# Two more weight slots in the expert stage, and the result stored in four parts

**Profile.** One profiled execution on the slowest core, in us unless ns is written; L12 is line 12 of the kernel. 1 busy time (PEld: TensorE's weight loads), 2 busy tenths in 40 slices (PEclk: granted clock), 3 DMA queues, 4 the chain that ended last, 5 costly groups with the idle time before them and its releaser, 6 DMA issues.

```text
span 1243.9 us, 20204 instructions
## 1 busy us (share of the span) xinstructions
PE 1138.2 (92%) x8575; PEld 863.4 (69%) x8575; DVE 750.1 (60%) x1209; ACT 302.1 (24%) x515; POOL 96.1 (8%) x88
## 2 busy tenths in 40 slices
PE   6999999998785779999999999899998888999997
PEld 5878857865343334996588888677778764888886
DVE  5678755442120114665787787677866557878774
ACT  5556233310010004333200000325345312000000
POOL 2011000000000000020000000000110551000000
PEclk9999999999897889999999999999999999999999
DMA  9650356189999999433856650334300428655500
GB/s 345 231 203 34 130 203 243 60 320 412 420 420 419 421 420 380 160 144 110 296 169 203 197 174 36 102 135 153 114 2 4 139 94 273 211 190 174 178 1 34
DMA packets 106641, 247.36 MB, mean 199 GB/s; under 512 B 7169, under 2 KB 61456, under 8 KB 94130
## 3 DMA queue, kind: packets, MB, share of 16 engines
q1 hardware_dynamic: 106356, 245.84, 53.8%
q0 software_dynamic: 144, 0.15, 0.0%
q10 hardware_dynamic: 46, 0.01, 0.0%
HBM read 244.93 MB, written 1.05 MB: 198 GB/s over the span
## 4 chain that ended last, share of the span: by engine, by line
PE 80%; DMA 8%; DVE 6%; SPq 2%; issue 2%; ACT 1%; POOL 0%; DVEq 0%
PE bank L494 17%; PE bank L496 16%; PE bank L495 16%; DMA arena<-expert_w_gate 8%; PE bank L352 7%; PE bank L1455 4%; PE bank L1470 2%; PE bank L2583 2%; SPq L307 1%; PE bank L2564 1%; PE bank L1507 1%; PE bank L2455 1%; DVE ring_w_rounded L540 1%; PE bank L1898 1%; PE bank L450 1%
## 5 line engine op out<-in xcount | busy, mean ns | idle before, releaser
L494 PE MATMUL bank<-work_rounded,work_rounded 128*128 128x512 f32 (+2 forms) x792 | 310.9, 393 | 11.1 <-DVE work_rounded L1832 5.2
L496 PE MATMUL bank<-work_rounded,work_rounded 128*128 128x512 f32 (+2 forms) x792 | 305.4, 386 | 0.0
L495 PE MATMUL bank<-ring_w_rounded,work_rounded 128*128 128x512 f32 (+2 forms) x704 | 272.2, 387 | 0.0
L494 PEld LDWEIGHTS bank<-work_rounded,work_rounded 128*128 128x128 f32 x792 | 148.7, 188 | 40.9 <-issue 8.2
L496 PEld LDWEIGHTS bank<-work_rounded,work_rounded 128*128 128x128 f32 x792 | 148.7, 188 | 28.0
L495 PEld LDWEIGHTS bank<-ring_w_rounded,work_rounded 128*128 128x128 f32 x704 | 132.9, 189 | 23.8 <-issue 0.7
L1349 ACT ACTIVATE arena<-bank 128x256 f32<-128x256 f32 x52 | 20.0, 384 | 419.3 <-PE bank L496 336.5
L1455 PE MATMUL bank<-arena 128*32 128x256 f32 x896 | 71.2, 441 | 40.8 <-DMA arena<-expert_w_gate 34.5
L1832 DVE TENSOR_TENSOR ring_w_rounded<-arena,work_rounded 128x1024 fp32r<-128x1024 f32 x84 | 102.9, 1225 | 2.9
L1831 DVE CAST work_rounded<-arena 128x1024 fp32r<-128x1024 f32 (+1 forms) x140 | 93.8, 670 | 0.3
L1455 PEld LDWEIGHTS bank<-arena 128*32 128x32 f32 x896 | 37.4, 126 | 72.8 <-issue 61.2
(11 more groups left out here) (431 smaller groups left out, 1631.9 us busy)
## 6 DMA issues: line engine op xcount, KB each, us to landing
arena<-expert_w_up SPq DMA_DIRECT2D x29, 1024.0 KB, 21.6
arena<-expert_w_down SPq DMA_DIRECT2D x28, 1024.0 KB, 26.0
arena<-expert_w_gate SPq DMA_DIRECT2D x27, 1024.0 KB, 16.8
arena<-ffn_w_gate SPq DMA_DIRECT2D x22, 1024.0 KB, 5.4
arena<-ffn_w_up SPq DMA_DIRECT2D x22, 1024.0 KB, 7.9
arena<-ffn_w_down SPq DMA_DIRECT2D x22, 1024.0 KB, 4.9
arena<-hy_w_in SPq DMA_DIRECT2D x12, 856.0 KB, 13.1
arena<-w_in SPq DMA_DIRECT2D x8, 1024.0 KB, 13.5
```

What stands on the lines that cost most here:

```text
L494: nc.tensor.matmul(out, lhsT[0], rhs[0], start=first, stop=False)
L495: nc.tensor.matmul(out, lhsT[0], rhs[1], start=False, stop=False)
L496: return nc.tensor.matmul(out, lhsT[1], rhs[0], start=False, stop=last)
```

**Old kernel.**

- three executions: 1247.03, 1249.56, 2323.17 us
- median: 1249.56 us
- the profiled execution's own time: 1245.68 us
- its span in the trace: 1243.9 us
- TensorE matmuls busy: 1138.2 us (92%)
- VectorE busy: 750.1 us (60%)
- ScalarE busy: 302.1 us (24%)
- read from HBM: 244.93 MB
- chain that ended last: PE 80%, DMA 8%, DVE 6%, SyncE's queue 2%

**Task.**

```python
def hierarchical_moe(h, w_group, b_group, w_expert, b_expert, w_gate, w_up, w_down):
    ...
        gate = (jax.nn.one_hot(g_sel, N_GROUPS, dtype=jnp.float32)[:, :, None]
                * local_w[:, None, :] * g_w[:, :, None]).reshape(S, N_EXPERTS)
        a = jnp.einsum('sd,edf->sef', hr, w_gate)
        u = jnp.einsum('sd,edf->sef', hr, w_up)
        act = jax.nn.silu(a) * u * gate[:, :, None].astype(hr.dtype)
        return jnp.einsum('sef,efd->sd', act, w_down)
...
def _swiglu(h, w_gate, w_up, w_down):
    return (jax.nn.silu(h @ w_gate) * (h @ w_up)) @ w_down
...
    for layer in range(DEPTH_2):
        ...
        x = x + y
        x = x + _swiglu(_rmsnorm(x, ffn_norm[layer]), ffn_w_gate[layer], ffn_w_up[layer], ffn_w_down[layer])
    return x
```

**Modification.** The constants are put in a new order, so that all that only later stages read lies together in three slots' room (with a pad), and slot 17 lies over the third. Slot 18 lies over the normalized, transposed activation of the router (`hT`), and its first transfer waits for the router's last logits. The branch for experts with more than 32 tokens, which read `hT`, makes it anew from `xn`. The later load of constants grows from 1.25 MB to 3 MB and the early one shrinks by as much as moved. Some semaphores are merged to make room for the new ones. In the last SwiGLU the second tile's first half is added as soon as its products are done, and each of the four sums is stored by itself.

```diff
+    late = ["decay", "pool", "sel", "rwmask", "rwcum", "rwcumx", "rwends", "eye2", "rwlev", "rwlevT", "tri"]
+    parts["pad"] = np.zeros((P, 3 * 2048 - sum(parts[k].shape[1] for k in late)))
...
-    for k, v in parts.items():
+    for k in ["ident", "cmask", "invf"] + late + ["pad", "ones", "strictP", "iota", "gidx"]:
+        v = parts[k]
...
-        SLOT, SLOTS, MORE = 2048, 8, 9
+        SLOT, SLOTS, MORE = 2048, 8, 11
+        TURNED_SLOT = 18
...
+            elif slots[0] < TURNED_SLOT:
+                name, base, at = "const", const, CONST["decay"][0] + (slots[0] - 15) * SLOT
             else:
-                name, base, at = "const", const, CONST["decay"][0] + (slots[0] - 15) * SLOT
+                name, base, at = "work", work, 0
...
+                    if slots[0] == TURNED_SLOT:
+                        late = ("logit.1",)
...
-        n_const1, n_const2 = CONST["decay"][1], CONST["sel"][1]
+        n_const1, n_late, n_const2 = CONST["decay"][1], CONST["tri"][1], CONST["ones"][0]
...
-            turn = itertools.cycle((15, 16, 0, 1, 2, 3, 8, 9, 10, 11, 12, 13, 14, 4, 5, 6, 7))
+            turn = itertools.cycle((15, 16, 17, 0, 1, 2, 3, 8, 9, 10, 11, 12, 13, 14, 4, 5, 6, 7, TURNED_SLOT))
...
                 for half in range(2):
+                    if half and i == T * n - 1:
+                        mm.then_inc(sem(f"first_half_{u}"), 1)
...
                 for t in range(T):
-                    dve.wait_ge(sem(f"down_{u}"), T * n - 1 + t)
+                    dve.wait_ge(sem(f"down_{u}"), T * n - 1)
                     for c in range(2):
-                        last = nc.vector.tensor_tensor(X[:, t, c * 512:(c + 1) * 512], X[:, t, c * 512:(c + 1) * 512],
-                                                       BANK[4 + 2 * t + c][:, :], ALU.add)
-                    last.then_inc(moved["Y4"] if t else sem(f"added_{u}"), 1)
+                        if t:
+                            dve.wait_ge(*((sem(f"down_{u}"), T * n) if c else (sem(f"first_half_{u}"), 1)))
+                        nc.vector.tensor_tensor(X[:, t, c * 512:(c + 1) * 512], X[:, t, c * 512:(c + 1) * 512],
+                                                BANK[4 + 2 * t + c][:, :], ALU.add) \
+                            .then_inc(moved["Y4"] if t and c else sem(f"added_{u}"), 1)
...
-            place("late_const", (15, 16), [(A["const_table"][:, n_const1:n_const2], const[:, n_const1:n_const2])])
+            place("late_const", (15, 16, 17), [(A["const_table"][:, n_const1:n_late], const[:, n_const1:n_late])])
...
+            for t in range(T):
+                for c in range(2):
+                    if t and c:
+                        await_moved(sp, "y_f1")
+                    else:
+                        sp.wait_ge(sem("added_f1"), 2 * t + c + 1)
+                    sp.dma_start(out[0, t * P:(t + 1) * P, c * 512:(c + 1) * 512], X[:, t, c * 512:(c + 1) * 512]) \
+                        .then_inc(sem("out"), 16)
             drained(sp, *[r for r in RINGS if not r.endswith("o")])
-            sp.dma_start(out[0].rearrange("(t p) d -> p t d", p=P), X[:, :, :]).then_inc(sem("out"), 16)
-            sp.wait_ge(sem("out"), 16)
+            sp.wait_ge(sem("out"), 64)
```

More of the change, by code:

```diff
@@ L165, in build @@
         BANK = [ctx.enter_context(nc.psum_tensor(f"bank{i}", [P, 512], F32)) for i in range(8)]
-        RINGS = {"D": BANK[0:4], "A": BANK[4:8],
+        RINGS = {"D": BANK[0:4], "A": BANK[4:8], "Ho": BANK[6:8],
                  "GU": BANK[0:2], "TT": BANK[2:4], "Y": [BANK[4:6]], "Z": BANK[6:8],
@@ L370, in build @@
         neghalf = sb("neghalf", [P, 32])
-        rowsmall = sb("rowsmall", [P, 512])
+        rowsmall = sb("rowsmall", [P, 432])
         stat = sb("stat", [P, 256])
@@ L905, in mixA_act @@
                 await_moved(act, f"ukv.1.{t}")
-                act.wait_ge(sem("kpe_copied"), t + 1)
+                act.wait_ge(sem("cn"), 2 * T + t + 1)
                 for j in range(2):
@@ L1005, in mixA_dve @@
                 nc.vector.tensor_copy(qk[:, t, 1, :, ND:], bc(proj[:, t, O["kpe"]:O["kpe"] + RD], H, 1)) \
-                    .then_inc(sem("kpe_copied"), 1)
+                    .then_inc(sem("cn"), 1)
             for t in range(T):
@@ L1162, in outputs @@
                 for hp in range(2):
-                    pe.wait_ge(sem("cprob"), 2 * t + hp + 1)
+                    pe.wait_ge(sem("prob"), T + 2 * t + hp + 1)
                     ps = fill(pe, "A", f"cprT.{t}.{hp}")
@@ L1217, in probabilities @@
                     ps = take(act, "A", f"cscore.{t}.{hp}")
-                    act.wait_ge(sem("cnmax"), 2 * t + hp + 1)
+                    act.wait_ge(sem("nmax"), 1 + 2 * t + hp + 1)
                     for i in range(2):
@@ L1272, in scores_max @@
                                             ps[:, :].rearrange("p (h n) -> p h n", h=2), AX.X, ALU.max,
-                                            negate=True).then_inc(sem("cnmax"), 1)
+                                            negate=True).then_inc(sem("nmax"), 1)
             norm_split_dve(dve, "b", "cross_norm_g", 1)
@@ L1295, in divide @@
                     h2 = slice(2 * hp, 2 * hp + 2)
-                    nc.vector.tensor_tensor(csc[:, h2, t], csc[:, h2, t], bc(r, S, 2), ALU.mult).then_inc(sem("cprob"), 1)
+                    nc.vector.tensor_tensor(csc[:, h2, t], csc[:, h2, t], bc(r, S, 2), ALU.mult).then_inc(sem("prob"), 1)
             def output_low(t):
@@ L1596, in body @@
                 await_moved(pe, f"x.{MIDDLE - 1}.1.1", f"moe.T.{MIDDLE - 1}", f"hg.{MIDDLE}.1")
+                for t in range(T):
+                    for half in range(2):
+                        transposed(pe, "Ho", f"ovf.hT.{t}.{half}", xn, t, half)
+                await_moved(pe, "ovf.hT.1.1")
                 banks = fill(pe, "Y4o", "y.ovf")
@@ L1782, in body @@
                 await_moved(dve, f"x.{MIDDLE - 1}.1.1")
+                for t in range(T):
+                    for half in range(2):
+                        ps = take(dve, "Ho", f"ovf.hT.{t}.{half}")
+                        V.tensor_tensor(hT[:, half * 4:half * 4 + 4, t * P:(t + 1) * P],
+                                        ps[:, :].rearrange("p (k n) -> p k n", k=4),
+                                        bc(gain_c[:, half * 4:half * 4 + 4], P, 2), ALU.mult).then_inc(moved["Ho"], 1)
                 for i in range(T * NE):
@@ L2082, in pair_turned @@
             def pair_turned(p):
-                pe.wait_ge(sem("fprob"), 2 * p + 2)
+                pe.wait_ge(sem("prob"), T + 4 + 2 * p + 2)
                 for h in (2 * p, 2 * p + 1):
@@ L2147, in fox_act @@
             for p in range(FH // 2):
-                act.wait_ge(sem("fnmax"), p + 1)
+                act.wait_ge(sem("nmax"), 5 + p + 1)
                 for h in (2 * p, 2 * p + 1):
@@ L2256, in pair_scores_dve @@
                 L(V.tensor_reduce(fst[:, 4, pair], fsc[:, pair, 0:P], AX.X, ALU.max, negate=True))
-                V.tensor_reduce(fst[:, 5, pair], fsc[:, pair, P:], AX.X, ALU.max, negate=True).then_inc(sem("fnmax"), 1)
+                V.tensor_reduce(fst[:, 5, pair], fsc[:, pair, P:], AX.X, ALU.max, negate=True).then_inc(sem("nmax"), 1)
             def pair_probs_dve(p):
@@ L2264, in pair_probs_dve @@
                     V.tensor_tensor(fsc[:, pair, lo:hi], fsc[:, pair, lo:hi], bc(fst[:, 6 + t, pair], hi - lo, 2),
-                                    ALU.mult).then_inc(sem("fprob"), 1)
+                                    ALU.mult).then_inc(sem("prob"), 1)
             def pair_gated_dve(p):
@@ L2689, in rwkv_act @@
         def rwkv_act(act):
-            norm_act(act, "f", X, ready=lambda t: await_moved(act, "y_f0") if t else act.wait_ge(sem("added_f0"), 1))
+            norm_act(act, "f", X, ready=lambda t: await_moved(act, "y_f0") if t else act.wait_ge(sem("added_f0"), 2))
             def x_high_act(name, x, count, tok=slice(0, S), half=slice(0, KD)):
@@ L2916, in rwkv_dve @@
                 dve.wait_ge(sem("hats"), t + 1)
-            dve.wait_ge(sem("const2_in"), 16)
+            dve.wait_ge(arrived[15], units[unit_at["late_const"]][3])
             peek(dve, "g.1.1")
```

**Estimate beforehand.** The prediction took the weight stream, with full DMA engines, to bound the expert stage. Its terms summed to about 7 us off an ordinary 1247.5, giving 1241 us, 8 times in 10 between 1236 and 1247.

**Effect.** The edit hardly moved the run time (-0.47%).

The changed kernel takes 1241.13 us (median of 5, 1239.72 to 1242.87) against 1247.68 us for the kernel before, whose executions go from 1246.43 to 1249.56 us (the one of 2323.17 us stands far apart and is left out). The ratio is 0.9953, 95% interval 0.9937 to 0.9969, which is 3.9 to 7.9 us less, 5.9 in the middle.

What follows compares the result with a forecast made beforehand.

Steps and rivals of the forecast that it cites:

- The weight stream sets the pace of the experts: Expert stage, 380 to 488 us: DMA engines full at 416 GB/s, TensorE busy 82.8 of 108 us; a 1 MB weight costs about 2.5 us.
- The slots are worth 4.5 us: Expert stage: both new weight slots together save about 4.5 us, which should reach the end because TensorE waits on the stream.
- the slot in the constants: Third in the slot order, before the wait at 208.12: its megabyte lands before the router, saving 2.5 us.
- closing the hole: Queue pause from 258.48 to 278.63 us: one more queued megabyte, in the turned-activation slot, recovers some 2 us.
- The store in parts: Kernel's end: three quarters sent during the last sums, the last quarter 0.6 us sooner with fewer bytes; saves 2 to 2.5 us.
- Smaller early constants: Early load of constants: being smaller, it may save half a microsecond.
- The feared other side: After the last quad: next projection's twelve transfers wait until near 488 us, starving its first products; gives back 10 us, about 1251.

**Why the time came out where it was predicted, and what was off.**

The main cause: the expert stage waits for its stream of weights, and two more buffers of 1 MB let one more megabyte move before the router and close most of a pause in the stream behind it. With both slots the last quad's last gate weight landed 194.6 to 194.9 us after the router, with the old seventeen 197.7 to 199.3; with the old slots put back into the changed kernel it was 1.2 us below the kernel before instead of 5.9. The store is the second cause, 2.6 us, and the rest of the edits seems to have taken back about 1.3.

- *The weight stream sets the pace of the experts.* Right. The DMA engines moved 420 to 421 GB/s from 380 to 470 us in both traces, and each earlier landing of a gate weight started the quad's products by as much earlier.
- *The slots are worth 4.5 us.* Right as far as the timed runs can tell: 4.7 us (change against change with old slots) and 5.0 us (with and without slots, both with the one store), each good to about 2 us by the intervals of its two ratios. The landing came 4.67 us earlier in the trace of the change, but part of that is luck. The 32 products that gather the first quad's tokens, whose end decides when the first buffers come free, took 5.44 us in the trace of before and 3.81 in that of the change, and old slots with a fast gather landed 1.6 us earlier than old slots with a slow one. Like with like, both slots brought 4.3 us after a slow gather and 3.1 after a fast one. And in the trace of the change 1.1 us was lost again at once: after 19.07 us of waiting, the last quad's 64 gate products ran at a lower clock and took 6.37 us instead of 5.23. The other kernel with both slots took 5.56, and all eight profiled kernels 5.00 to 6.37, so this is no fixed price of the change.
- *2.5 us from the slot in the constants, and 2 us from closing the hole that the queue leaves while it waits for the first gate products.* The two sources are right. With the slot in the constants 14.1 MB had moved in the 80 us up to the router's last logits, without it 13.0 to 13.2, about one weight less, which is 2.5 us of the stream. But the hole was taken as a fixed 2 us, from one execution, and it is not fixed: against a full stream it cost 2.0 to 2.1 us where TensorE's clock had fallen in the gather ahead of it, and 0.6 where it had not. The turned slot is in part an insurance against that clock.
- *The store in parts gives 2 to 2.5 us.* A little small: 2.6 us by the kernel before with the store in parts alone, and in the traces 3.3 us from the last product to the end instead of 5.9. The two parts of the sum were as described. The last issue came 0.74 us after the last product instead of 1.47, and the span ended 2.5 us after that issue of 256 KB instead of 4.4 after the one of 1 MB.
- *Smaller early constants may give half a microsecond.* This term failed. The new order of the constants, the merged semaphores and the longer branch, without slots and store, cost 1.2 us (interval from 0.1 less to 2.6 more), and a second pair of runs says 1.4, so no gain of half a microsecond showed. In the last layer's mixer TensorE stood 10.3 to 11.8 us in waits for nothing visible in all six profiled kernels with these edits, slots or not, and 8.7 to 8.8 us in the two without them. Nearly all these waits end 1.2 to 1.6 us after a 16 KB transfer of instructions has landed, whole multiples of 256 instructions apart, and the edits moved these places by 33 instructions. So the term that the prediction left out is the longer program, the likely cause; the constants' place was not tried alone. The Trainium skill, on the page "Runtime: NRT & Kernel Launch", section "Instruction fetch mechanics", says that an engine's instructions are refilled in blocks of 16 KiB, 256 instructions, and that crossing a block is mostly hidden. These traces agree on the blocks, but here the crossings were not all hidden, with single waits of up to 3.7 us.
- *The feared other side: the next projection's weights wait for the last quad's slots.* The wait came, and cost nothing. The DMA engines were half idle from 476 to 482 us (share 0.47), but the lead of the change was 3.3 us at the last add of the experts (485.3 against 488.6) and still 3.3 us when that layer's mixer had added its output (605.9 against 609.2). The projection's first weights were in time.

The sum can be checked with two runs that do not use the change itself: both slots with the rest of the edits but one store took 3.7 us less, the store alone 2.6, together 6.3 us, against 5.9 measured and 7 forecast. That the median came within 0.2 us of the forecast time is luck in part: the gain is known only to 3.9 to 7.9 us, one of the forecast's terms probably had the wrong sign, and 1247.5 less the 5.9 us measured would be 1241.6.

**What to carry to other kernels.**

In a stage that waits for its weight stream, look for the moments when the DMA engines idle shortly before or early in it: a buffer is worth the bytes that it lets move into such a moment, here 2.5 us for the one that brought 1 MB forward and 0.5 to 1.9 us for the one that closed the hole. By the same argument, not tried here, it is worth nothing once the stream is full. A hole that is read from one trace can be larger or smaller in the next. A final store can be cut so that only its last part follows the last sum. And edits that make room, such as new places for constants, merged semaphores and a longer branch that is never taken, should be timed alone, since here they seem to have taken back about a fifth of the gain.

**What the runs showed of the hardware.**

TensorE's clock differs between executions at the same point. The same 32 products took 3.81 us in four profiled kernels and 5.44 in four others, where the granted clock from 270 to 273 us was 0.50 to 0.53, near the lower of its two levels (1.2 of 2.4 GHz), behind a stretch in which TensorE waited for VectorE's choice of experts. The two kernels with both slots, which are the same up to there, had one of each. The Trainium skill, on the page "TensorE: Matmul & The Clock Gate", section "What's actually happening", says that the number of matmuls that run at the lower rate varies from run to run of one kernel; these traces agree, with 1.6 us between the two cases. It moved the release of the first slots from 277 to 279 us, and with it the size of the hole in the stream.

TensorE can stand still for its own program. In the mixer's small products, between 880 and 1003 us, 8.7 to 11.5 us of its waits stood at the ends of blocks of 256 instructions, each until 1.2 to 1.6 us after a 16 KB transfer of instructions had landed.

A store of 256 KB landed 2.0 to 2.1 us after its issue and one of 1 MB 4.0 us after it, so a quarter of the bytes took half the time.
